# A new order of the on-chip buffers, without the unused one in front, in a hybrid decoder layer

## The chip, the cores and the metric

The kernel runs on one core of a Trainium2 chip. The metric is the device time in microseconds of one execution, as the median over several runs. TensorE does the matrix products, VectorE (DVE) and ScalarE (ACT) the elementwise work, GpSimd (POOL) a few small operations, and SyncE (SP) issues most of the DMAs. SBUF is the on-chip memory with 128 partitions, in which all buffers of this text lie; PSUM holds the results of TensorE in eight banks.

## The reference

One pre-norm decoder layer on 256 positions of width 1,024, with 16 heads of 64. Half of the heads use block-sparse attention (with 256 positions there is one block, so it is plain causal attention), the other half a mixture of three dilated windows. Cut to what matters:

```python
h = rmsnorm(x, attn_norm)
qkv = jnp.einsum('bsd,de->bse', h, w_in).reshape(B, S, 3, N_HEADS, HEAD_DIM)
q, k, v = rope(qkv[:, :, 0]), rope(qkv[:, :, 1]), qkv[:, :, 2]
o_moba = moba_attention(q[:, :, :a], k[:, :, :a], v[:, :, :a])
o_dil = dilated_mixture(q[:, :, a:], k[:, :, a:], v[:, :, a:])
mixed = jnp.concatenate([rmsnorm(o_moba, moba_out_norm), rmsnorm(o_dil, dil_out_norm)], axis=-1)
x = x + jnp.einsum('bse,ed->bsd', mixed, w_out)
h = rmsnorm(x, ffn_norm)
g = jnp.einsum('bsd,df->bsf', h, w_gate)
u = jnp.einsum('bsd,df->bsf', h, w_up)
x = x + jnp.einsum('bsf,fd->bsd', jax.nn.silu(g) * u, w_down)
return rmsnorm(x, final_norm)
```

## The kernel before

All weights come as blocks of 128 rows by 512 float32 columns, from one array in the order of use. They pass through a ring of twelve slots: raw receives them by DMA (L251, four blocks to a transfer; L258, one or two blocks to a transfer for the first twelve), ScalarE writes their rounded part to w_hi (L546 for two blocks, L552 for one), VectorE the rest to w_lo (L726 and L746). TensorE multiplies each block in three passes (L293, L294, L295): the moving operand is a slot of w_hi or w_lo, with 512 columns, and the stationary operand is a 128x128 piece of the input in two parts, x_hi and x_lo, later o_hi and o_lo, or h_hi and h_lo. There are 48 blocks for q, k and v, 16 for the output projection, and 132 for the feed-forward part, which is walked in 11 chunks of 256 hidden columns (a loop of nine between a first and a last chunk). The table PLAN sets after which block the pieces of the attention are done (turns, scores, probabilities, values, residual).

In the opening SP issues four loads of the transposed input (L248, into o_sb under the name xT) between the first seven loads of weights (L258). ScalarE scales the input into x_hi (L585), VectorE makes x_lo (L743), and each block of weights is split as soon as it has come. At the end VectorE adds the last product to xs (L913) and multiplies with the final gain (L905), ScalarE sums the squares (L577), GpSimd makes the inverse root (L947, L948), ScalarE scales rot (L706), and SP stores rot in four pieces (L284).

A buffer is made by a call of sb(name, shape, type). The buffers are laid one after the other in the order of these calls, each rounded up to 32 bytes, from byte 16,512 of every partition on. In this version the first is front, 480 float32 wide, which no instruction uses; behind it come the large buffers, and the small ones at the end:

```python
        sb("front", [P, FRONT_W])
        raw = sb("raw", [P, RING, NB])
        w_hi = sb("w_hi", [P, RING, NB], f32r)
        w_lo = sb("w_lo", [P, RING, NB], f32r)
        x_hi = sb("x_hi", [P, KT, SEQ], f32r)
```

Of the kernel before, what the change touches and what calls it, by code (L numbers as in the profile page):

```python
# [21 lines left out]
SEQ, D_MODEL, HEAD_DIM, D_FF = 256, 1024, 64, 2816  # L22
EPS = 1e-6
MEAN_SCALE = D_MODEL ** -0.5
P = 128
SH = SEQ // P
KT = D_MODEL // P
NB = 512
# [8 lines left out]
FC = 256  # L37
NCH = D_FF // FC
FT = FC // P
# [20 lines left out]
C_END = C_MASK + 2 * MASK_W  # L60

G_ATTN, G_MIX, G_FFN, G_END = 0, KT, 2 * KT, 3 * KT

FRONT_W = 480

# [56 lines left out]
def build(nc, x, x_turned, weights, gains, final_norm, table, out):  # L124
    f32, f32r, bf16 = mybir.dt.float32, mybir.dt.float32r, mybir.dt.bfloat16
    ALU, ACT = mybir.AluOpType, mybir.ActivationFunctionType
    ctx = ExitStack()
    with ctx:
        def sb(name, shape, dt=f32):
            return ctx.enter_context(nc.sbuf_tensor(name, shape, dt))  # L130
# [1 line left out]
        def sem(name):  # L132
            return ctx.enter_context(nc.semaphore(name))


        sb("front", [P, FRONT_W])
        raw = sb("raw", [P, RING, NB])
        w_hi = sb("w_hi", [P, RING, NB], f32r)
        w_lo = sb("w_lo", [P, RING, NB], f32r)
        x_hi = sb("x_hi", [P, KT, SEQ], f32r)  # L140
        x_lo = sb("x_lo", [P, KT, SEQ], f32r)
        o_hi = sb("o_hi", [P, KT, SEQ], f32r)
        o_lo = sb("o_lo", [P, KT, SEQ], f32r)
        h_hi = sb("h_hi", [P, FT * SH, P], f32r)
        h_lo = sb("h_lo", [P, FT * SH, P], f32r)
        hid = sb("hid", [P, SH, FC])
        silu = sb("silu", [P, SH, FC])
        xs = sb("xs", [P, SH, D_MODEL])
        gain_out = sb("gain_out", [P, D_MODEL])
        scaled = sb("scaled", [P, 2, NB])  # L150
        rot = sb("rot", [P, 2, SH, GW])
        rope_a = sb("rope_a", [P, GW])
        rope_b = sb("rope_b", [P, GW])
        vals = sb("vals", [P, 2, SH, GW])
# [3 lines left out]
        probs = sb("probs", [P, 4, NB])  # L158
        probsT = sb("probsT", [P, 2, NB])
        o_sb = sb("o_sb", [P, 2, SH, GW])  # L160
        junk = sb("junk", [P, D_MODEL], bf16)
        warm = sb("warm", [P, NB], bf16)
        rotary = sb("rotary", [P, SH, 2 * HEAD_DIM])
        tab = sb("tab", [P, C_END])
        neg_max = sb("neg_max", [P, 2, SH, GH])
        sums = sb("sums", [P, 2, SH, GH])
        rsums = sb("rsums", [P, 2, SH, GH])
        gain = sb("gain", [P, G_END])
        warm_out = sb("warm_out", [P, 2])
        ssq = sb("ssq", [P, 10])  # L170
        ssq2 = sb("ssq2", [P, 10])
        msq = sb("msq", [P, 10])
        rstd = sb("rstd", [P, 10])
        neg_half = sb("neg_half", [P, 10])
        normed = rot[:]

        xT = o_sb[:].rearrange("p g s (a t) -> p (g s a) t", t=SEQ)

        bank = [ctx.enter_context(nc.psum_tensor(f"bank{i}", [P, NB], f32)) for i in range(8)]

# [845 lines left out]
```

## Time and profile before

| What | us |
|---|---|
| median of 3 runs | 319.38 |
| lowest and highest run | 319.23, 319.52 |
| the profiled execution, its own time | 319.38 |
| its span, first to last instruction | 317.6 |

| Engine | busy us | share of the span | instructions |
|---|---|---|---|
| TensorE, matmul (PE) | 307.6 | 97% | 1518 |
| TensorE, weight load (PEld) | 252.9 | 80% | 1518 |
| VectorE (DVE) | 194.9 | 61% | 295 |
| ScalarE (ACT) | 161.5 | 51% | 270 |
| GpSimd (POOL) | 8.6 | 3% | 24 |

The profile is of one execution. Busy time is that in which an engine has an instruction of the program under way; matmuls overlap, so a busy TensorE is not one at its peak, and the distance between the starts of two matmuls says more than the length of one. The chain of waits follows the work that ended last back from the last instruction, at each step to what released it. Idle time is put down to what ended it. The granted clock is the share of full speed that TensorE had.

### The profile page before, as it was taken

The numbers are of one execution on the slowest core, as the hardware profiler recorded it, in microseconds if no ns is written. First come the engines' busy times: TensorE is split into PE (matmuls) and PEld (weight loads), VectorE is DVE, ScalarE is ACT, GpSimd is POOL, SyncE is SP. The second block draws the span as 40 slices with busy tenths as digits, with TensorE's granted clock in tenths as the row PEclk, the third lists the DMA queues.
The fourth block names the chain that finished last, engine by engine and source line by source line (L and its number), as shares of the span: only waits on it lengthen the run. The fifth ranks groups of instructions, "written<-read, shape, count | busy, mean of one in ns | idle before, by whom it ended". The sixth has DMA issues, their size and how long they took to land.

```text
span 317.6 us, 4349 instructions
## 1 busy us (share of the span) xinstructions
PE 307.6 (97%) x1518; PEld 252.9 (80%) x1518; DVE 194.9 (61%) x295; ACT 161.5 (51%) x270; POOL 8.6 (3%) x24
## 2 busy tenths in 40 slices
PE   7799999999999999999999999999999999999991
PEld 3588878888888888888888888888888888888881
DVE  3678987688987767847263555546372818182625
ACT  4785667527378148836262534536353536162424
POOL 0001000000000000200000000000000000000002
PEclk9999999999999999999999999999999999999999
DMA  6996653432433316485536271808182736351003
GB/s 205 383 415 263 216 187 130 132 133 89 176 134 133 134 24 241 151 314 194 204 137 259 91 305 41 350 13 334 54 290 106 270 126 262 134 215 50 0 2 132
DMA packets 9660, 55.82 MB, mean 176 GB/s; under 512 B 1200, under 2 KB 1328, under 8 KB 3760
## 3 DMA queue, kind: packets, MB, share of 16 engines
q1 hardware_dynamic: 9360, 55.12, 47.0%
q10 hardware_dynamic: 288, 0.54, 0.4%
q8 instruction: 8, 0.13, 0.2%
q14 instruction: 4, 0.03, 0.0%
HBM read 54.60 MB, written 1.05 MB: 175 GB/s over the span
## 4 chain that ended last, share of the span: by engine, by line
PE 94%; DMA 3%; SPq 1%; ACT 1%; DVE 0%; POOLq 0%; issue 0%; POOL 0%
PE bank L293 28%; PE bank L295 28%; PE bank L294 27%; PE bank L368 3%; DMA raw<-in_weights 3%; PE bank L352 2%; PE bank L463 2%; PE bank L320 1%; PE bank L338 1%; PE bank L341 1%; PE bank L378 1%; PE bank L303 1%; SPq L258 0%; SPq L248 0%; PE bank L343 0%; PE bank L342 0%
## 5 line engine op out<-in xcount | busy, mean ns | idle before, releaser
L546 ACT ACTIVATE w_hi<-raw 128x1024 fp32r<-128x1024 f32 x94 | 96.9, 1054 | 46.9 <-PE bank L295 41.8
L726 DVE TENSOR_TENSOR w_lo<-raw,w_hi 128x1024 fp32r<-128x1024 f32 x94 | 111.5, 1219 | 7.3 <-ACT w_hi L546 7.3
L293 PE MATMUL bank<-w_hi,x_hi 128*128 128x512 f32 x272 | 108.9, 401 | 2.3 <-DVE w_lo L746 2.3
L295 PE MATMUL bank<-w_hi,x_lo 128*128 128x512 f32 x272 | 106.3, 391 | 0.0
L294 PE MATMUL bank<-w_lo,x_hi 128*128 128x512 f32 x272 | 106.0, 390 | 0.0
L293 PEld LDWEIGHTS bank<-w_hi,x_hi 128*128 128x128 f32 x272 | 51.1, 188 | 14.0 <-DVE w_lo L746 4.0
L295 PEld LDWEIGHTS bank<-w_hi,x_lo 128*128 128x128 f32 x272 | 51.1, 188 | 11.0
L294 PEld LDWEIGHTS bank<-w_lo,x_hi 128*128 128x128 f32 x272 | 51.2, 188 | 9.8
L875 DVE TENSOR_TENSOR h_lo<-bank,h_hi 128x512 fp32r<-128x512 f32 x10 | 6.9, 692 | 66.5 <-ACT h_hi L666 66.5
L293 PE MATMUL bank<-w_hi,h_hi 128*128 128x512 f32 x80 | 31.2, 390 | 0.0
L295 PE MATMUL bank<-w_hi,h_lo 128*128 128x512 f32 x80 | 31.1, 389 | 0.0
L294 PE MATMUL bank<-w_lo,h_hi 128*128 128x512 f32 x80 | 31.1, 389 | 0.0
L666 ACT ACTIVATE h_hi<-bank 128x512 fp32r<-128x512 f32 x10 | 6.0, 598 | 47.4 <-PE bank L463 47.4
L630 ACT ACTIVATE probs<-probs,neg_max 128x128 f32<-128x128 f32 (+1 forms) x32 | 14.1, 443 | 7.9 <-DVE neg_max L806 7.9
L295 PEld LDWEIGHTS bank<-w_hi,h_lo 128*128 128x128 f32 x80 | 15.0, 188 | 3.1
L294 PEld LDWEIGHTS bank<-w_lo,h_hi 128*128 128x128 f32 x80 | 15.0, 188 | 3.1
L293 PEld LDWEIGHTS bank<-w_hi,h_hi 128*128 128x128 f32 x80 | 15.0, 188 | 3.1
L293 PE MATMUL bank<-w_hi,o_hi 128*128 128x512 f32 x40 | 16.4, 411 | 0.0
L870 DVE SCALAR_TENSOR_TENSOR hid<-bank,rstd,silu 128x256 f32<-128x256 f32 x22 | 10.0, 483 | 9.4 <-ACT silu L661 9.3
L295 PE MATMUL bank<-w_hi,o_lo 128*128 128x512 f32 x40 | 15.6, 391 | 0.0
L294 PE MATMUL bank<-w_lo,o_hi 128*128 128x512 f32 x40 | 15.6, 390 | 0.0
L368 PEld LDWEIGHTS bank<-vals,probsT 128*128 128x128 f32 x96 | 12.2, 191 | 0.9
(76 smaller groups left out, 242.3 us busy)
## 6 DMA issues: line engine op xcount, KB each, us to landing
raw<-in_weights SPq DMA_DIRECT2D x46, 1024.0 KB, 4.8
raw<-in_weights SPq DMA_DIRECT2D x5, 512.0 KB, 9.2
o_sb<-in_x_turned SPq DMA_DIRECT2D x4, 256.0 KB, 7.0
xs<-in_x SPq DMA_DIRECT2D x2, 512.0 KB, 9.1
out<-rot SPq DMA_DIRECT2D x4, 256.0 KB, 2.0
raw<-in_weights SPq DMA_DIRECT2D x2, 256.0 KB, 4.1
gain_out<-in_final_norm ACTq DMA_DIRECT2D x1, 512.0 KB, 6.1
tab<-in_table SPq DMA_DIRECT2D x1, 384.0 KB, 8.6
```

The costliest lines, as they stand in the source:

```text
L293: pe.matmul(dst, a_hi, w1, start=first, stop=False)
L294: pe.matmul(dst, a_hi, w2, start=False, stop=False)
L295: return pe.matmul(dst, a_lo, w1, start=False, stop=last)
L352: ins = pe.transpose(bank[6][:, i * P:(i + 1) * P], probs[:, T % 4, i * P:(i + 1) * P], ident)
L368: ins = pe.matmul(bank[7][:, head * HEAD_DIM:(head + 1) * HEAD_DIM], probsT[:, T % 2, at:at + P], vals[:, g, b, head * HEAD_DIM:(head + 1) ...
L463: ins = pe.transpose(bank[6][:, (t * SH + s) * P:(t * SH + s + 1) * P], hid[:, s, t * P:(t + 1) * P], ident)
L546: act.activation(w_hi[:, slot:slot + 2, :], raw[:, slot:slot + 2, :], ACT.Copy).then_inc(hi_ready, 1)
L630: ins = act.activation(piece, piece, ACT.Exp, bias=neg_max[:, g, half, head:head + 1], scale=-1.0, accum_out=sums[:, g, half, head:head + 1])
L666: act.activation(dst, bank[6][:], ACT.Copy).then_inc(ht_hi, 1)
L726: dve.tensor_tensor(w_lo[:, slot:slot + 2, :], raw[:, slot:slot + 2, :], w_hi[:, slot:slot + 2, :].bitcast(f32), ALU.subtract).then_inc(lo ...
L870: dve.scalar_tensor_tensor(hid[:, s, :], bank[4 + s][:, FC:2 * FC], rstd[:, 6 + s:7 + s], silu[:, s, :], ALU.mult, ALU.mult).then_inc(hid_ ...
L875: dve.tensor_tensor(parts[1], bank[6][:], parts[0].bitcast(f32), ALU.subtract).then_inc(ht_lo, 1)
```

## The change

The line with front and its width go, and the calls of sb come in another order. No size, no type, no instruction, no wait and no DMA is changed; the view xT still lies on o_sb and normed on rot. Line numbers behind the list fall by five. The starts that result, in bytes within a partition:

| Buffer | bytes | start before | start after | before, past a multiple of 2,048 | after, past a multiple of 256 |
|---|---|---|---|---|---|
| raw | 24,576 | 18,432 | 16,512 | 0 | 128 |
| w_hi | 24,576 | 43,008 | 41,088 | 0 | 128 |
| w_lo | 24,576 | 67,584 | 65,664 | 0 | 128 |
| xs | 8,192 | 133,120 | 90,240 | 0 | 128 |
| tab | 4,608 | 215,040 | 98,432 | 0 | 128 |
| gain_out | 4,096 | 141,312 | 103,136 | 0 | 224 |
| x_hi | 8,192 | 92,160 | 111,328 | 0 | 224 |
| x_lo | 8,192 | 100,352 | 119,520 | 0 | 224 |
| o_hi | 8,192 | 108,544 | 127,712 | 0 | 224 |
| rot | 8,192 | 149,504 | 144,096 | 0 | 224 |
| probs | 8,192 | 190,464 | 186,080 | 0 | 224 |
| o_sb (and xT) | 8,192 | 202,752 | 198,368 | 0 | 224 |
| hid | 2,048 | 129,024 | 212,096 | 0 | 128 |
| h_hi | 2,048 | 124,928 | 214,144 | 0 | 128 |

The shift by 32 bytes from gain_out on comes from gain, which is 96 bytes wide. After all buffers 1,920 bytes more are free.

```diff
--- before.py
+++ after.py
@@ -60,8 +60,6 @@
 C_END = C_MASK + 2 * MASK_W
 
 G_ATTN, G_MIX, G_FFN, G_END = 0, KT, 2 * KT, 3 * KT
-
-FRONT_W = 480
 
 
 
@@ -132,23 +130,20 @@
         def sem(name):
             return ctx.enter_context(nc.semaphore(name))
 
-
-        sb("front", [P, FRONT_W])
         raw = sb("raw", [P, RING, NB])
         w_hi = sb("w_hi", [P, RING, NB], f32r)
         w_lo = sb("w_lo", [P, RING, NB], f32r)
+        xs = sb("xs", [P, SH, D_MODEL])
+        tab = sb("tab", [P, C_END])
+        gain = sb("gain", [P, G_END])
+        gain_out = sb("gain_out", [P, D_MODEL])
+        scaled = sb("scaled", [P, 2, NB])
         x_hi = sb("x_hi", [P, KT, SEQ], f32r)
         x_lo = sb("x_lo", [P, KT, SEQ], f32r)
         o_hi = sb("o_hi", [P, KT, SEQ], f32r)
         o_lo = sb("o_lo", [P, KT, SEQ], f32r)
-        h_hi = sb("h_hi", [P, FT * SH, P], f32r)
-        h_lo = sb("h_lo", [P, FT * SH, P], f32r)
-        hid = sb("hid", [P, SH, FC])
-        silu = sb("silu", [P, SH, FC])
-        xs = sb("xs", [P, SH, D_MODEL])
-        gain_out = sb("gain_out", [P, D_MODEL])
-        scaled = sb("scaled", [P, 2, NB])
         rot = sb("rot", [P, 2, SH, GW])
+        rotary = sb("rotary", [P, SH, 2 * HEAD_DIM])
         rope_a = sb("rope_a", [P, GW])
         rope_b = sb("rope_b", [P, GW])
         vals = sb("vals", [P, 2, SH, GW])
@@ -158,23 +153,25 @@
         probs = sb("probs", [P, 4, NB])
         probsT = sb("probsT", [P, 2, NB])
         o_sb = sb("o_sb", [P, 2, SH, GW])
-        junk = sb("junk", [P, D_MODEL], bf16)
-        warm = sb("warm", [P, NB], bf16)
-        rotary = sb("rotary", [P, SH, 2 * HEAD_DIM])
-        tab = sb("tab", [P, C_END])
+        normed = rot[:]
+
+        xT = o_sb[:].rearrange("p g s (a t) -> p (g s a) t", t=SEQ)
         neg_max = sb("neg_max", [P, 2, SH, GH])
         sums = sb("sums", [P, 2, SH, GH])
         rsums = sb("rsums", [P, 2, SH, GH])
-        gain = sb("gain", [P, G_END])
+        warm = sb("warm", [P, NB], bf16)
         warm_out = sb("warm_out", [P, 2])
+        junk = sb("junk", [P, D_MODEL], bf16)
+        silu = sb("silu", [P, SH, FC])
+        hid = sb("hid", [P, SH, FC])
+        h_hi = sb("h_hi", [P, FT * SH, P], f32r)
+        h_lo = sb("h_lo", [P, FT * SH, P], f32r)
+
         ssq = sb("ssq", [P, 10])
         ssq2 = sb("ssq2", [P, 10])
         msq = sb("msq", [P, 10])
         rstd = sb("rstd", [P, 10])
         neg_half = sb("neg_half", [P, 10])
-        normed = rot[:]
-
-        xT = o_sb[:].rearrange("p g s (a t) -> p (g s a) t", t=SEQ)
 
         bank = [ctx.enter_context(nc.psum_tensor(f"bank{i}", [P, NB], f32)) for i in range(8)]
```

## Rows read from the trace of the kernel before

**Rows 1.** The page: span, TensorE's busy time, the chain by engine.

```profile
span 317.6 us, 4349 instructions
PE 307.6 (97%) x1518; PEld 252.9 (80%) x1518; DVE 194.9 (61%) x295; ACT 161.5 (51%) x270; POOL 8.6 (3%) x24
...
PE 94%; DMA 3%; SPq 1%; ACT 1%; DVE 0%; POOLq 0%; issue 0%; POOL 0%
```

**Rows 2.** Busy time, clock and DMA by stretch of the span; first the header.

```profile
core 0: us, PE busy (x) PEld busy (x) DVE busy (x) ACT busy (x) POOL busy (x), PEclk, DMA share, GB/s
0.50:5.50 5.00, 4.32 (x10) 1.34 (x10) 0.76 (x2) 2.62 (x5) 0.11 (x1) 1.00 0.57 178
5.50:12.50 7.00, 5.08 (x21) 3.75 (x21) 4.44 (x8) 3.59 (x7) 0.00 (x0) 1.00 0.97 340
15.00:17.00 2.00, 2.00 (x10) 1.65 (x9) 1.93 (x4) 2.00 (x5) 0.00 (x0) 1.00 1.01 424
...
15.00:60.00 45.00, 45.00 (x250) 37.05 (x248) 37.04 (x75) 31.41 (x64) 0.90 (x2) 1.00 0.65 245
130.00:300.00 170.00, 170.00 (x771) 140.69 (x770) 88.21 (x97) 77.62 (x99) 1.97 (x2) 1.00 0.49 182
```

**Rows 3.** Who waited for whom: us in total, times, longest us.

```profile
ACT w_hi L546 <- PE bank L295: 41.8, 28, 1.7
...
PE bank L293 <- DVE w_lo L746: 2.3, 3, 1.3
```

**Rows 4.** The chain in order of time, opening: start us, us, what.

```profile
3.54 9.01 DMA raw<-in_weights
...
12.58 0.64 ACT w_hi L552
...
13.24 0.71 DVE w_lo L746
...
13.99 0.50 PE bank L293
```

**Rows 5.** The same chain, the end of the span.

```profile
311.09 0.70 DVE xs L913
...
314.02 0.72 ACT rot L706
```

**Rows 6.** The page's DMA issues: count, KB each, us to landing.

```profile
raw<-in_weights SPq DMA_DIRECT2D x46, 1024.0 KB, 4.8
...
out<-rot SPq DMA_DIRECT2D x4, 256.0 KB, 2.0
```

**Rows 7.** The page's groups: count, busy us, mean ns, idle before.

```profile
L295 PE MATMUL bank<-w_hi,x_lo 128*128 128x512 f32 x272 | 106.3, 391 | 0.0
...
L295 PE MATMUL bank<-w_hi,h_lo 128*128 128x512 f32 x80 | 31.1, 389 | 0.0
...
L293 PE MATMUL bank<-w_hi,o_hi 128*128 128x512 f32 x40 | 16.4, 411 | 0.0
```

**Rows 8.** TensorE in order of time, in the loop: start us, us.

```profile
150.34 0.39 PE L293 MATMUL bank<-w_hi,h_hi 128*128 128x512 f32 x1
...
153.51 0.39 PE L295 MATMUL bank<-w_hi,h_lo 128*128 128x512 f32 x1
```

**Rows 9.** Instructions on w_lo up to 45 us: duration ns min/median/max.

```profile
L294 PEld LDWEIGHTS bank<-w_lo,x_hi x49: 187/188/192, 6.4 to 44.5; 128*128 128x128 f32 x49
...
L746 DVE TENSOR_TENSOR w_lo<-raw,w_hi x8: 685/690/694, 5.5 to 16.2; 128x512 fp32r<-128x512 f32 x8
```

**Rows 10.** The lines of the two splits over the span, likewise.

```profile
L546 ACT ACTIVATE w_hi<-raw x94: 1042/1052/1075, 15.9 to 295.7; 128x1024 fp32r<-128x1024 f32 x94
...
L726 DVE TENSOR_TENSOR w_lo<-raw,w_hi x94: 1212/1218/1226, 17.0 to 297.8; 128x1024 fp32r<-128x1024 f32 x94
```

**Rows 11.** DMA packets from 5.5 to 12.5 and from 15 to 17 us.

```profile
DMA packets 842, 2.38 MB, mean 340 GB/s; under 512 B 95, under 2 KB 95, under 8 KB 842
...
DMA packets 145, 0.85 MB, mean 424 GB/s; under 512 B 15, under 2 KB 15, under 8 KB 68
```

## The prediction

> **What bounds the kernel now.** I read the shares first, then the chain of waits, then stretches of the span, and last the groups of instructions that touch the moved buffers. TensorE is busy 307.6 of 317.6 us, and 94% of the chain that ended last lies on it; DMA has 3% of that chain [rows 1]. The stretches say where this holds: from 15 to 60 us TensorE is busy 45.00 of 45.00 us, from 130 to 300 us 170.00 of 170.00, while VectorE has 37.04 and 88.21 there, and ScalarE 31.41 and 77.62 [rows 2]. In the list of waits the only time that a matmul of the three passes waits for weights is 2.3 us in 3 waits, all on the single-block subtractions of L746, which belong to the opening [rows 3]. After it neither splits nor loads show up ahead of a matmul.
>
> Two ends are not covered by matmuls. In the opening the chain goes through one load of weights that is issued at 3.54 us and lands 9.01 us later, at 12.55 us, then a copy (0.64) and a subtraction (0.71), and only at 13.99 us do the matmuls start for good [rows 4]. The DMA engines are busy 0.97 of the stretch from 5.5 to 12.5 us and move 340 GB/s there [rows 2]. At the end the chain leaves TensorE at 311.09 us and goes through single operations, the last one ScalarE's scaling at 314.02 us, to a store that lands 2.0 us after its issue [rows 5, 6].
>
> **What the change removes, adds and moves.** Each engine has the same instructions in the same order with the same waits, and each DMA has the same sizes and the same place in its queue. Nothing is removed but 1,920 bytes per partition that nobody used. What differs is the start of each buffer. Before, every large buffer starts at a multiple of 2,048 bytes. After, raw, w_hi, w_lo, xs, tab, hid, h_hi and h_lo start 128 bytes past a multiple of 256, and x_hi, x_lo, o_hi, o_lo, rot, vals, qkT, probs, o_sb and gain_out 224 bytes past one. So the whole question is the price of a start, paid by each instruction or packet that uses one, and where it is paid on the path.
>
> *TensorE.* The three-pass matmuls are 272 + 80 + 40 = 392 of each pass, 1,176 in all [rows 7]. In the loop their starts are regular: 150.34 and 153.51 us are 14 matmuls apart [rows 8], 226.4 ns each for 512 columns at a granted clock of 1.00 (2.4 GHz), so 213.3 ns are columns and about 13 ns are something else. Their weights slot goes through all twelve slots of w_hi and w_lo, while ScalarE and VectorE write other slots and DMA writes raw, and the mean length of the third pass stays at 389 ns with h_lo and 391 with x_lo [rows 7]. The loads of x_hi (128 columns, starting at alternate multiples of 512 bytes) take 187 to 192 ns [rows 9] inside a period of 226, so 35 ns of room hide a longer load. What no row shows is a start that is not a multiple of 256 bytes. Bounds for one matmul: nothing, or the next step that the rows have, the step between these two means, that is +2 ns x 1,176 = +2.4 us; below nothing I come back with the rivals. I take zero, since the number of columns sets the period and the phase of the slot (0 or 512 bytes for x, twelve places for w) leaves no mark on it.
>
> By the Trainium skill, page "SBUF — State Buffer", section "Specifications (TRN2)", SBUF is read in lines of 16 bytes; all new starts are multiples of 32, so by that nothing is added on any engine. No row here has such a start, so the trace doesn't decide it.
>
> *VectorE and ScalarE.* The split of a pair takes 1,042 to 1,075 ns on ScalarE and 1,212 to 1,226 on VectorE over 94 instances each [rows 10]. If every one gained as much as that spread (33 and 14 ns), 94 x 33 = 3.1 us on ScalarE would lie in idle time: its splits wait 41.8 us for TensorE [rows 3]. On the path are about four operations of the opening and six of the end; 10 x 14 ns = 0.14 us is the upper bound, zero the lower. I take zero. If the cover of the splits went, by VectorE falling behind, it would be in the stretch after the opening, where VectorE is busy 37.04 of 45.00 us [rows 2]: 8 us of slack over 45.
>
> *DMA in the opening.* Here the start is paid by packets. The engines are loaded to 0.57 of 5.0 us and 0.97 of 7.0 us, 2.85 + 6.8 = 9.6 us of work ahead of the critical landing, and a slower packet passes straight into it. Bounds: nothing, because no byte is added; or what cutting the data finer costs in this trace. From 5.5 to 12.5 us there are 842 packets for 2.38 MB (2.8 KB each) at 340 GB/s, from 15 to 17 us, there are 145 for 0.85 MB (5.9 KB each) at 424 GB/s [rows 2, 11]. An off-grid start can at worst cut each packet once more, into twice as many, which is the step between these two: 424/340 - 1 = 25% of 9.6 us, +2.4 us. I take a value near the lower end, +0.15 us (1.5% of 9.6): the additional cut makes a short piece, not a halving, and part of the 25% is the ramp of the queues.
>
> The Trainium skill, page "DMA: Bandwidth & Descriptors", section "How a descriptor splits into AXI transactions", says that a transaction must begin at a multiple of 256 bytes and that the bytes ahead of an unaligned start still cost beats of 32. For o_sb (224 bytes ahead, 7 beats on the 64 of 2,048 bytes) that is 11%, for the single blocks of raw 6%, for its pairs 3%; over the bytes of the opening about 6% of 9.6 us, an estimate of +0.6 us, and a total of 320.0. The trace has only aligned starts, so the row neither supports nor denies it; it is the second rival below.
>
> *DMA later.* The ring's loads of 1,024 KB land 4.8 us after issue [rows 6], and no matmul waits for one. A slower packet only eats idle time of the queue, until loads took a whole ring longer. *The store* of four pieces reads rot, now 224 bytes off: 2.0 us to landing [rows 6]; if the same 1.5% holds, +0.03.
>
> **Sum.** The profiled execution took 319.38 us, which is the median of the three runs too: 317.6 of span and 1.8 around it. 319.38 + 0 (TensorE) + 0 (splits) + 0.15 (opening) + 0.03 (store) = 319.56, so 319.6 us. A comparison of this kernel can tell about 0.2%, 0.64 us, from no change.
>
> **The rivals.** *First, matmuls take longer (slower).* If the 13 ns beyond the columns contain a fetch of the operand whose length depends on where its row starts, then each of the 1,176 matmuls pays. One TensorE cycle (0.42 ns at 2.4 GHz) is +0.5 us, 1 ns is +1.2 us (320.6), 2 ns +2.4 (321.8). It decides from 0.54 ns a matmul on. For it: TensorE is the chain, and nothing would hide this. Against it: an extremely even period over twelve slots and three operands. Chance 0.17.
>
> *Second, the opening's packets pay more (slower).* The same mechanism as my small term, at 5 to 25% of 9.6 us: +0.5 to +2.4 us, at 10% it is 320.4. It decides from 7% (0.64 us) on. For it: engines at 0.97, and a chain that goes through them. Against it: the bytes stay the same. Chance 0.16, a third of it within 0.2%.
>
> *Third, the old starts collide (faster).* With every buffer on the same multiple, streams of TensorE, VectorE, ScalarE and DMA might meet in the same part of the memory, and x_hi, h_hi and o_sb now lie elsewhere relative to the w buffers. If this freed 1 ns of a matmul, the result would be 319.38 - 1.2 = 318.2 us. Against it: raw, w_hi and w_lo keep their distance to each other, and VectorE needs 1,218 ns for 1,024 columns and 690 for 512 [rows 9, 10], 1.03 ns a column, the same with and without other traffic; 424 GB/s of DMA beside full TensorE [rows 2] leaves no sign of a quarrel. Chance 0.11.
>
> *Fourth, nothing at all happens:* the unused buffer and the order don't matter, 319.4 us. I count this to the forecast, since 0.2 us can't be told from it.
>
> **How the numbers follow.** Forecast (0 to +0.5 us, nothing elsewhere) 0.56, first rival 0.17, second 0.16, third 0.11. Faster by over 0.2%: the third rival and a little noise, 0.11. Slower: the first (0.15 of it beyond 0.64 us), two thirds of the second (0.11) and 0.03 of the forecast's edge, 0.29. Same: the rest, 0.60. The range leaves out the third rival's 318.2 and the far ends of the first and second (from 2 ns a matmul, from 17% of the opening): 319.0 to 321.0.
>
> **What would show each step.** Matmuls of the loop 226 ns apart and group means of the third pass at 389 and 391 ns mean that TensorE doesn't care; any shift of the means, or of the 170.00 us loop stretch's count, speaks for the first rival. The start of the unbroken matmuls (13.99 us) and the landing of the load at 12.55 show the opening's term directly: later by 0.15 by my sum, by 0.5 or more by the second rival. VectorE's 1,218 and ScalarE's 1,052 ns show the price of a start on those engines, which should not reach the span. I am wrong if the time from 14 to 311 us changes by more than 0.3 us, or if the opening moves by over 0.6.

## The result, and the profile after

The changed kernel takes 325.07 us (324.78 to 325.24, 4 runs) against 319.45 us of the kernel before in the same session (319.23 to 319.55, 4 runs): a ratio of 1.0178, 95% interval 1.0158 to 1.0199. I had forecast 319.6 us and no difference that can be told; it is slower by 5.6 us.

The page of the changed kernel, its span, engines and chain (to be held against [rows 1]; its lines behind the list stand three lower, not five as the section on the change has it, so that L293, L294 and L295 are now L290, L291 and L292):

```profile
span 323.4 us, 4349 instructions
PE 313.2 (97%) x1518; PEld 253.4 (78%) x1518; DVE 195.4 (60%) x295; ACT 162.0 (50%) x270; POOL 8.5 (3%) x24
...
PE 95%; DMA 2%; ACT 1%; SPq 1%; DVE 0%; POOLq 0%; issue 0%; POOL 0%
```

TensorE has the same 1,518 instructions and is busy 5.6 us longer, the span is 5.8 us longer. VectorE and ScalarE gain 0.5 us each. The loop stretch, with the columns of [rows 2]:

```profile
130.00:300.00 170.00, 170.00 (x759) 138.18 (x758) 85.94 (x93) 76.63 (x98) 1.87 (x2) 1.00 0.50 182
```

The loop stretch from 130 to 300 us holds 759 instructions of TensorE where it held 771, with the engine busy throughout and the granted clock at 1.00 (2.4 GHz) in both. So TensorE does not wait more there, and the clock is the same; each matmul takes longer. In order of time, in the loop, first before and then after:

```profile
161.01 0.40 PE L293 MATMUL bank<-w_hi,x_hi 128*128 128x512 f32 x1
...
163.75 0.39 PE L293 MATMUL bank<-w_hi,x_hi 128*128 128x512 f32 x1
```

```profile
162.98 0.39 PE L290 MATMUL bank<-w_hi,x_hi 128*128 128x512 f32 x1
...
167.20 0.39 PE L290 MATMUL bank<-w_hi,x_hi 128*128 128x512 f32 x1
```

From 162.98 to 167.20 us there are 18 matmuls on x: 234.4 ns each. Before, 12 matmuls on x from 161.01 to 163.75 us were 228.3 ns apart (the 226.4 of [rows 8] is a step between matmuls on h, so it is not the number to compare with). Over the whole kernel the mean step between neighbouring matmuls on x went from 227.9 to 234.0 ns, and between those on h from 226.8 to 228.4. The groups of the page (against [rows 7]: count, busy us, mean ns of one):

```profile
L290 PE MATMUL bank<-w_hi,x_hi 128*128 128x512 f32 x272 | 110.4, 406 | 2.4 <-DVE w_lo L743 2.4
L292 PE MATMUL bank<-w_hi,x_lo 128*128 128x512 f32 x272 | 107.7, 396 | 0.0
L291 PE MATMUL bank<-w_lo,x_hi 128*128 128x512 f32 x272 | 107.7, 396 | 0.0
...
L290 PE MATMUL bank<-w_hi,h_hi 128*128 128x512 f32 x80 | 31.4, 392 | 0.0
L291 PE MATMUL bank<-w_lo,h_hi 128*128 128x512 f32 x80 | 31.3, 391 | 0.0
L292 PE MATMUL bank<-w_hi,h_lo 128*128 128x512 f32 x80 | 31.1, 389 | 0.0
...
L290 PE MATMUL bank<-w_hi,o_hi 128*128 128x512 f32 x40 | 16.6, 415 | 0.0
```

The means of before that [rows 7] does not hold are from the same groups of its page. With x_hi and x_lo the means of the three passes go from 401, 390 and 391 to 406, 396 and 396 ns: 272 x (5 + 6 + 5) = 4.4 us. The o matmuls rise from 411, 390 and 391 to 415, 396 and 397: 40 x 16 = 0.6 us. The h matmuls rise by 2, 2 and 0: 80 x 4 = 0.3 us. Together 5.3 of the 5.8 us, with means that are rounded to 1 ns over 1,176 matmuls. From 130 to 300 us the median length of the third pass with x_lo is 397 ns, and it was 389, while with h_lo it stays at 389 (duration in ns, min/median/max):

```profile
L292 PEld LDWEIGHTS bank<-w_hi,x_lo x165: 187/188/192, 130.9 to 299.7; 128*128 128x128 f32 x165
L292 PE MATMUL bank<-w_hi,x_lo x165: 391/397/400, 131.1 to 299.9; 128*128 128x512 f32 x165
...
L292 PE MATMUL bank<-w_hi,h_lo x72: 387/389/391, 151.2 to 293.2; 128*128 128x512 f32 x72
```

The weight loads themselves still take 188 ns.

The loss does not need another engine. Shortly before the end there is a stretch in which VectorE, ScalarE and GpSimd do nothing and no DMA moves data, in the kernel before and in the changed one (columns of [rows 2]):

```profile
304.50:307.00 2.50, 2.50 (x12) 2.07 (x12) 0.00 (x0) 0.00 (x0) 0.00 (x0) 1.00 0.00 0
```

```profile
310.10:312.60 2.50, 2.50 (x12) 2.03 (x11) 0.00 (x0) 0.00 (x0) 0.00 (x0) 1.00 0.00 0
```

In it six matmuls on o take from 305.45 to 306.81 us before, 226.7 ns each, and from 311.04 to 312.44 us after, 233.3 ns each:

```profile
305.45 0.39 PE L293 MATMUL bank<-w_hi,o_hi 128*128 128x512 f32 x1
...
306.81 0.39 PE L293 MATMUL bank<-w_hi,o_hi 128*128 128x512 f32 x1
```

```profile
311.04 0.39 PE L290 MATMUL bank<-w_hi,o_hi 128*128 128x512 f32 x1
...
312.44 0.40 PE L290 MATMUL bank<-w_hi,o_hi 128*128 128x512 f32 x1
```

The other terms did not move by anything that can be told. The opening's chain with the start of the matmul that was at 13.99 us before (against [rows 4]), and the end's chain (against [rows 5]):

```profile
2.60 6.98 DMA raw<-in_weights
...
11.01 0.50 PE bank L290
```

```profile
14.05 0.50 PE L290 MATMUL bank<-w_hi,x_hi 128*128 128x512 f32 x1
```

```profile
316.86 0.70 DVE xs L910
```

The last addition starts 6.5 us ahead of the end of the span, as before (317.6 - 311.09, 323.4 - 316.86). In the opening the chain now goes through a load that is issued earlier, and through an earlier matmul (11.01 us); the run no_front below, whose time is that of before, has such a chain too. The later matmul, at which the chain of before joined TensorE at 13.99 us, starts at 14.05 us. The DMA engines move 349 GB/s from 5.5 to 12.5 us, where it was 340. The splits keep their durations (against [rows 10]):

```profile
L543 ACT ACTIVATE w_hi<-raw x94: 1041/1052/1074, 16.1 to 301.1; 128x1024 fp32r<-128x1024 f32 x94
...
L723 DVE TENSOR_TENSOR w_lo<-raw,w_hi x94: 1211/1218/1226, 17.1 to 303.2; 128x1024 fp32r<-128x1024 f32 x94
```

### The profile page after: what moved, and what is told of

It is laid out like the page before. It is cut to its first block, busy times and chain, and to the rows that moved or that the text cites. A ratio compares the mean times of both kernels' runs of the same rounds, so it can differ in the third digit from the quotient of the medians.

```text
span 323.4 us, 4349 instructions
## 1 busy us (share of the span) xinstructions
PE 313.2 (97%) x1518; PEld 253.4 (78%) x1518; DVE 195.4 (60%) x295; ACT 162.0 (50%) x270; POOL 8.5 (3%) x24
## 4 chain that ended last, share of the span: by engine, by line
PE 95%; DMA 2%; ACT 1%; SPq 1%; DVE 0%; POOLq 0%; issue 0%; POOL 0%
PE bank L290 28%; PE bank L291 28%; PE bank L292 28%; PE bank L365 3%; DMA raw<-in_weights 2%; PE bank L349 2%; PE bank L460 1%; PE bank L317 1%; PE bank L335 1%; PE bank L338 1%; PE bank L375 1%; PE bank L300 1%; PE bank L339 0%; PE bank L340 0%; POOLq L126 0%; SPq L255 0%
## 5 line engine op out<-in xcount | busy, mean ns | idle before, releaser
L290 PE MATMUL bank<-w_hi,x_hi 128*128 128x512 f32 x272 | 110.4, 406 | 2.4 <-DVE w_lo L743 2.4
L292 PE MATMUL bank<-w_hi,x_lo 128*128 128x512 f32 x272 | 107.7, 396 | 0.0
L291 PE MATMUL bank<-w_lo,x_hi 128*128 128x512 f32 x272 | 107.7, 396 | 0.0
L290 PEld LDWEIGHTS bank<-w_hi,x_hi 128*128 128x128 f32 x272 | 51.2, 188 | 15.5 <-DVE w_lo L743 4.1
L292 PEld LDWEIGHTS bank<-w_hi,x_lo 128*128 128x128 f32 x272 | 51.2, 188 | 12.4
L291 PEld LDWEIGHTS bank<-w_lo,x_hi 128*128 128x128 f32 x272 | 51.3, 189 | 10.9
L290 PE MATMUL bank<-w_hi,h_hi 128*128 128x512 f32 x80 | 31.4, 392 | 0.0
L291 PE MATMUL bank<-w_lo,h_hi 128*128 128x512 f32 x80 | 31.3, 391 | 0.0
L292 PE MATMUL bank<-w_hi,h_lo 128*128 128x512 f32 x80 | 31.1, 389 | 0.0
L290 PEld LDWEIGHTS bank<-w_hi,h_hi 128*128 128x128 f32 x80 | 15.0, 188 | 3.3
L292 PEld LDWEIGHTS bank<-w_hi,h_lo 128*128 128x128 f32 x80 | 15.0, 188 | 3.3
L291 PEld LDWEIGHTS bank<-w_lo,h_hi 128*128 128x128 f32 x80 | 15.0, 188 | 3.1
L290 PE MATMUL bank<-w_hi,o_hi 128*128 128x512 f32 x40 | 16.6, 415 | 0.0
L292 PE MATMUL bank<-w_hi,o_lo 128*128 128x512 f32 x40 | 15.9, 397 | 0.0
L291 PE MATMUL bank<-w_lo,o_hi 128*128 128x512 f32 x40 | 15.8, 396 | 0.0
```

The lines of the kernel that those rows point to most:

```text
L290: pe.matmul(dst, a_hi, w1, start=first, stop=False)
L291: pe.matmul(dst, a_hi, w2, start=False, stop=False)
L292: return pe.matmul(dst, a_lo, w1, start=False, stop=last)
```

## The experiments

What has to be explained: matmuls whose stationary operand is x or o pay, those with h hardly, although both stream from the same w_hi and w_lo. The first theories are a start of the stationary operand that is bad in itself (A), a bad start of the moving operand (B), and the order of the buffers (C). In the changed kernel x_hi starts 224 bytes past a multiple of 256 and h_hi 128 past one, as w_hi does. Each experiment changes starts only. For each I show the third pass on x_lo and on h_lo from the groups of its page (line, operands, count, busy us, mean ns); before they are 391 and 389 [rows 7].

**The unused buffer taken out, the order kept (no_front).** From the kernel before:

```diff
@@ -136 +135,0 @@
-        sb("front", [P, FRONT_W])
```

> The kernel before with the unused front buffer taken out and nothing else: every large buffer then starts 128 bytes past a multiple of 2,048. Theory A (the stationary operand's start decides: a weight load from a start that is not a multiple of 64 bytes costs its matmul about 6 ns): 319.4 to 319.8 us, matmuls with x_hi stay near 228 ns apart, at most 1 or 2 ns more as h_hi shows at 128 in the changed kernel. Theory B (the moving operand's start, w_hi and w_lo at 128 past a multiple of 2,048, decides): 325 us. Theory C (it is the new order, that is the distance between buffers, not the phase of a start): 319.4 us.

319.4 us, ratio 0.9995 (0.9979 to 1.0011).

```profile
L294 PE MATMUL bank<-w_hi,x_lo 128*128 128x512 f32 x272 | 106.3, 391 | 0.0
...
L294 PE MATMUL bank<-w_hi,h_lo 128*128 128x512 f32 x80 | 31.1, 389 | 0.0
```

All starts are 128 bytes past a multiple of 2,048, and nothing is lost. That half of the change is free, and theory B falls: w_hi at 128 is no worse than at 0, with x at 128 too.

**The new order with the buffer in front (order_front).** From the changed kernel:

```diff
+        sb("front", [P, 480])
         raw = sb("raw", [P, RING, NB])
```

> The new order with the unused front buffer put back: raw, w_hi, w_lo, xs, tab and h_hi start at a multiple of 256 bytes again, x_hi, x_lo, o_hi and o_lo at 96 past one (32 past a multiple of 64). Theory A: 325 us, matmuls with x_hi about 234 ns apart, with h_hi 227. Theory B: 319.4 us. Theory C: 325 us.

324.97 us, ratio 1.0155 (1.0117 to 1.0194). All of the loss comes with the order, and none with taking out the front buffer. Two of the 272 matmuls on x_lo lie in the opening and took 0.63 us each, which adds almost 2 ns to their mean:

```profile
L293 PE MATMUL bank<-w_hi,x_lo 128*128 128x512 f32 x272 | 108.2, 398 | 0.0
...
L293 PE MATMUL bank<-w_hi,h_lo 128*128 128x512 f32 x80 | 31.1, 389 | 0.0
```

**Only x and o moved by 32 bytes, in the old order (x32).**

```diff
@@ -139,0 +140 @@
+        sb("pad_x", [P, 8])
@@ -143,0 +145 @@
+        sb("pad_h", [P, 504])
```

> The kernel before with 32 bytes of padding ahead of x_hi and 2,016 behind o_lo, so that only x_hi, x_lo, o_hi and o_lo start 32 bytes off and all others stay on multiples of 2,048. Theory A: 936 matmuls load one of these as weights, 936 x 6 ns = 5.6 us more, 325.0 us, and h matmuls unchanged at 227 ns. Theory B and theory C: 319.4 us.

323.64 us, ratio 1.0121 (1.0083 to 1.0159): 4.3 us for 936 matmuls, 4.6 ns each, without any new order. Theory C falls: it is the phase, that is where a start lies within 2,048 bytes, and not the order or the distance in the large. The x matmuls pay, the h matmuls next to nothing:

```profile
L297 PE MATMUL bank<-w_hi,x_lo 128*128 128x512 f32 x272 | 107.6, 395 | 0.0
...
L297 PE MATMUL bank<-w_hi,h_lo 128*128 128x512 f32 x80 | 31.2, 390 | 0.0
```

**32 bytes behind gain, in the new order (gain_pad).** From the changed kernel:

```diff
         gain = sb("gain", [P, G_END])
+        sb("pad_gain", [P, 8])
```

> The changed kernel with 32 bytes of padding behind gain: x_hi, x_lo, o_hi and o_lo come back to a multiple of 256 bytes, while h_hi and h_lo go from 128 to 160 past one; w_hi and w_lo stay at 128. Theory A: matmuls with x_hi back to about 228 ns, those with h_hi and h_lo (240 of them) up to 234: 319.5 + 240 x 6 ns = 321.0 us. Theory B and theory C: 325 us.

324.84 us, ratio 1.0156 (1.0119 to 1.0194). This is the run that broke theory A, which said 321.0; theories B and C said 325, but had fallen by no_front and x32. x_hi is at a multiple of 256 again, and its matmuls still pay; h_hi went from 128 to 160 past one, and now pays too:

```profile
L293 PE MATMUL bank<-w_hi,x_lo 128*128 128x512 f32 x272 | 108.1, 397 | 0.0
...
L293 PE MATMUL bank<-w_hi,h_lo 128*128 128x512 f32 x80 | 31.6, 395 | 0.0
```

What x (0) and h (160) have in common here is that both differ from w_hi, which is at 128; what h had in the changed kernel (128), and x in the run without the front buffer (128), is that they agree with it. So the fourth theory: the difference between the starts of the moving and the stationary operand decides (D). The pieces of x, o and h lie 512 bytes apart and the slots of w 2,048, so a difference of the starts stays the same for all of them, past 512.

**Only the weights ring (raw, w_hi and w_lo) moved by 32 bytes (w32).**

```diff
@@ -136,0 +137 @@
+        sb("pad_w", [P, 8])
@@ -139,0 +141 @@
+        sb("pad_x", [P, 504])
```

> The kernel before with raw, w_hi and w_lo moved by 32 bytes (pads of 32 and 2,016 bytes around them), all other large buffers on multiples of 2,048. Theory A (a stationary operand's own start decides): 319.4 us, since x_hi, o_hi and h_hi did not move. Theory D (the difference between the starts of the moving and the stationary operand decides; a multiple of 512 is free, 32, 96 and 128 past one cost about 5 to 6 ns a matmul): all 1,176 matmuls pay, 319.4 + 1,176 x 5 ns = 325.3 us, h matmuls at 232 to 234 ns as well.

325.49 us, ratio 1.0195 (1.0178 to 1.0212), where theory D said 325.3 and theory A 319.4. x_hi, o_hi and h_hi stay on multiples of 2,048 (they lie one step of 2,048 further on), and all 1,176 matmuls pay, 6.2 us / 1,176 = 5.3 ns each:

```profile
L297 PE MATMUL bank<-w_hi,x_lo 128*128 128x512 f32 x272 | 107.4, 395 | 0.0
...
L297 PE MATMUL bank<-w_hi,h_lo 128*128 128x512 f32 x80 | 31.6, 395 | 0.0
```

**Everything moved by 32 bytes (all32).**

```diff
-FRONT_W = 480
+FRONT_W = 488
```

> The kernel before with the unused front buffer 32 bytes wider, so that every large buffer starts 32 bytes past a multiple of 2,048 and all differences stay. Theory A: x_hi and the others start off a multiple of 64, 324 to 325.5 us, matmuls 233 ns apart. Theory D: 319.4 us, matmuls 227 to 228 ns apart.

319.33 us, ratio 1.0004 (0.9995 to 1.0014). Starts that are 32 past a multiple of 64 cost nothing in the total, as long as all have them:

```profile
L295 PE MATMUL bank<-w_hi,x_lo 128*128 128x512 f32 x272 | 106.3, 391 | 0.0
...
L295 PE MATMUL bank<-w_hi,h_lo 128*128 128x512 f32 x80 | 31.1, 389 | 0.0
```

**The new order with its phases put right (order_phase).** From the changed kernel:

```diff
@@ -140,0 +141 @@
+        sb("pad_x", [P, 360])
@@ -166,0 +168 @@
+        sb("pad_h", [P, 408])
```

> The new order with 1,440 bytes of padding ahead of x_hi and 1,632 ahead of h_hi, so that x_hi, x_lo, o_hi, o_lo, h_hi and h_lo start 128 bytes past a multiple of 2,048 as w_hi and w_lo do; o_sb, probs and vals are at 1,152 past one, hid and silu at 544. Theory D: 319.4 us, matmuls with x_hi 228 ns apart. Theory C (the order itself): 325 us.

319.38 us, ratio 1.0003 (0.9994 to 1.0013). The change's order costs nothing once x, o and h agree with w. hid, which short matmuls turn with the unit matrix in tab, is 32 bytes past a multiple of 256 there and tab 128, and the total shows no price for it.

```profile
L294 PE MATMUL bank<-w_hi,x_lo 128*128 128x512 f32 x272 | 106.2, 390 | 0.0
...
L294 PE MATMUL bank<-w_hi,h_lo 128*128 128x512 f32 x80 | 31.1, 389 | 0.0
```

**The period (x256_h64).**

```diff
@@ -139,0 +140 @@
+        sb("pad_x", [P, 64])
@@ -143,0 +145 @@
+        sb("pad_h", [P, 464])
@@ -145,0 +148 @@
+        sb("pad_hid", [P, 496])
```

> The kernel before with x_hi, x_lo, o_hi and o_lo 256 bytes past a multiple of 2,048 and h_hi and h_lo 64 past one, w_hi and w_lo on it. Theory D with a period of 256 bytes: x matmuls free (227 to 228 ns), the 240 h matmuls pay 5 ns, 320.6 us. Theory D with a period of 512 bytes: both pay, 319.4 + 936 x 5 + 240 x 5 ns = 325.3 us. Theory A: 319.4 us, as all starts are multiples of 64.

321.17 us (2 runs), ratio 1.0062 (1.0042 to 1.0082). A difference of 256 is free, one of 64 is not: the x matmuls stand at 391 as before, and the h matmuls pay 7 ns. What counts is the difference past a multiple of 256 bytes. 240 x 7 ns = 1.7 us, close to the measured 1.9; I had said 1.2, from 5 ns.

```profile
L298 PE MATMUL bank<-w_hi,x_lo 128*128 128x512 f32 x272 | 106.4, 391 | 0.0
...
L298 PE MATMUL bank<-w_hi,h_lo 128*128 128x512 f32 x80 | 31.6, 396 | 0.0
```

**Which read meets which?** While a matmul streams, the weights of the next one are loaded: in the loop of before a matmul starts at 155.10 us and takes 0.39 us, and the load for the next one starts at 155.10 us too and takes 0.19. Two theories go on from theory D: the stream meets its own weights (E), or the load of the next (F). The run xlo64 moves x_lo and o_lo alone, from the kernel before:

```diff
@@ -140,0 +141 @@
+        sb("pad_a", [P, 16])
@@ -141,0 +143 @@
+        sb("pad_b", [P, 496])
@@ -142,0 +145 @@
+        sb("pad_c", [P, 16])
@@ -143,0 +147 @@
+        sb("pad_d", [P, 496])
```

> The kernel before with x_lo and o_lo alone 64 bytes off, all other operands of the three passes on multiples of 2,048. By theory D 312 matmuls meet a difference, 319.4 + 312 x 6 ns = 321.2 us, either way; the question is which ones. Theory F (a matmul's moving read meets the load of the NEXT matmul's weights): the second pass, under which x_lo is loaded, is the long one, so the step from L294 to L295 is 233 ns and that from L295 to L293 stays at 227 to 228. Theory E (a matmul's moving read meets its OWN weights): the step from L295 to L293 is 233 ns, that from L294 to L295 stays at 227. (Lines as in the kernel before; padding lines shift them.)

322.02 us, ratio 1.0084 (1.0067 to 1.0101), 2.6 us where both theories said 1.8. The groups are the first, the third and the second pass; before they are 401, 391 and 390:

```profile
L297 PE MATMUL bank<-w_hi,x_hi 128*128 128x512 f32 x272 | 108.8, 400 | 2.2 <-DVE w_lo L750 2.2
L299 PE MATMUL bank<-w_hi,x_lo 128*128 128x512 f32 x272 | 107.8, 396 | 0.0
L298 PE MATMUL bank<-w_lo,x_hi 128*128 128x512 f32 x272 | 106.6, 392 | 0.0
```

The third pass, which has x_lo as its own weights, rises by 5 ns, the second, under which x_lo is loaded, by 2. (h_lo stays on a multiple of 2,048 here.) That speaks for E, but not cleanly. The run lo64 makes the streamed and the loaded operand agree at every moment:

```diff
@@ -138,0 +139 @@
+        sb("pad_w", [P, 16])
@@ -139,0 +141 @@
+        sb("pad_x", [P, 48])
@@ -140,0 +143 @@
+        sb("pad_a", [P, 16])
@@ -141,0 +145 @@
+        sb("pad_b", [P, 48])
@@ -142,0 +147 @@
+        sb("pad_c", [P, 16])
@@ -143,0 +149 @@
+        sb("pad_d", [P, 48])
@@ -144,0 +151 @@
+        sb("pad_e", [P, 16])
@@ -145,0 +153 @@
+        sb("pad_f", [P, 48])
```

> The kernel before with w_lo and x_lo, o_lo, h_lo all 64 bytes past a multiple of 256, w_hi and x_hi, o_hi, h_hi on one. In the second pass w_lo streams with x_hi as its own weights while x_lo is loaded for the third; in the third w_hi streams with x_lo as its own weights while the next x_hi is loaded. Theory F: at every moment the streamed and the loaded operand agree past 256, so nothing is lost: 319.4 us, all steps 227 to 228 ns. Theory E: the second and third passes, 784 matmuls, meet a difference of 64: 319.4 + 784 x 6 ns = 324.1 us.

322.72 us, ratio 1.0104 (1.0087 to 1.0121). Theory F falls, since by it nothing was to be lost: 3.3 us are. Theory E said 4.7, all of it on the second and third pass. By the means these rise by 3 and 1 ns, while the first, whose own operands agree, rises by 4:

```profile
L301 PE MATMUL bank<-w_hi,x_hi 128*128 128x512 f32 x272 | 110.0, 405 | 2.6 <-DVE w_lo L754 2.6
L302 PE MATMUL bank<-w_lo,x_hi 128*128 128x512 f32 x272 | 106.9, 393 | 0.0
L303 PE MATMUL bank<-w_hi,x_lo 128*128 128x512 f32 x272 | 106.6, 392 | 0.0
```

So the price of a matmul doesn't hang on its own two operands alone, and theory E falls too. Two more runs move one part each, first w_lo alone (wlo64):

```diff
@@ -138,0 +139 @@
+        sb("pad_w", [P, 16])
@@ -139,0 +141 @@
+        sb("pad_x", [P, 496])
```

> The kernel before with w_lo alone 64 bytes off. Only the second pass streams from it: its own weights (x_hi, o_hi, h_hi) and the weights loaded meanwhile (x_lo, o_lo, h_lo) both differ from it by 64. If a difference to the matmul's own weights costs a and one to the weights loaded meanwhile costs b, with a + b = 6.3 ns (h matmuls in the run with h at 64), and the two add up: 392 x 6.3 ns = 2.5 us more, 321.9 us. If instead the cost hangs on a phase that changes from one instruction to the next, w_lo brings two changes in each three matmuls as x_lo alone did (8.9 ns per three): 392 x 8.9 = 3.5 us, 322.9 us.

323.88 us, ratio 1.0138 (1.0121 to 1.0155). Both expectations are too low (321.9 and 322.9). One buffer of the four that the passes on x use is off, and it costs 4.4 us, almost three quarters of what w32 cost with both:

```profile
L295 PE MATMUL bank<-w_hi,x_hi 128*128 128x512 f32 x272 | 109.8, 404 | 2.3 <-DVE w_lo L748 2.3
L296 PE MATMUL bank<-w_lo,x_hi 128*128 128x512 f32 x272 | 107.1, 394 | 0.0
L297 PE MATMUL bank<-w_hi,x_lo 128*128 128x512 f32 x272 | 107.1, 394 | 0.0
```

The rise is shared out over all three passes (3, 4 and 3 ns), although the third streams from w_hi with x_lo as its weights, both on a multiple of 256. Then x_hi and o_hi alone (xhi64):

```diff
@@ -139,0 +140 @@
+        sb("pad_x", [P, 16])
@@ -140,0 +142 @@
+        sb("pad_a", [P, 48])
@@ -141,0 +144 @@
+        sb("pad_b", [P, 16])
@@ -142,0 +146 @@
+        sb("pad_c", [P, 48])
@@ -143,0 +148 @@
+        sb("pad_d", [P, 384])
```

> The kernel before with x_hi and o_hi alone 64 bytes off, x_lo, o_lo and the h buffers on a multiple of 256. Counted per three passes of x and o (312 of them): own weights differ in the first and second pass (2a), weights loaded meanwhile differ in the first and third (2b), so 2 x 6.3 = 12.6 ns if costs add up, 312 x 12.6 = 3.9 us, 323.3 us. If the cost hangs on a phase that changes from one instruction to the next, x_hi alone makes as many changes as x_lo alone, and the time is that of the run with x_lo alone, 322.0 us.

323.36 us, ratio 1.0122 (1.0105 to 1.0138), which is the 323.3 of costs that add up; for the run on w_lo such a sum said 321.9 where 323.88 was measured, so I don't take it as shown.

The changed kernel, too, has long matmuls whose own operands agree. Its h buffers agree with w_hi and w_lo past 256, and still the first matmuls on h behind a run of matmuls on x can be long:

```profile
167.90 0.40 PE L290 MATMUL bank<-w_hi,h_hi 128*128 128x512 f32 x1
...
169.75 0.39 PE L292 MATMUL bank<-w_hi,h_lo 128*128 128x512 f32 x1
...
173.15 0.39 PE L292 MATMUL bank<-w_hi,h_lo 128*128 128x512 f32 x1
```

The first eight of these are 231 ns apart, the next fifteen 227. In another chunk, from 151.2 us on, the step is 227 almost at once. So a matmul's time also depends on what ran before it, which can account for the rise of the h groups by 2, 2 and 0 ns.

No run was faster than the kernel before. The one without the front buffer and the two with agreeing phases equal it within their intervals, and the first of them does so with 1,920 bytes of SBUF more.

## Why the prediction was wrong, point by point

- *TensorE, zero.* This is the step that failed, with +2.4 us as its upper bound. Measured: 4 to 6 ns on each of the 936 matmuls with x or o by the group means, 5.0 of the 5.8 us, and 0.3 us on those with h. I wrote that "the phase of the slot (0 or 512 bytes for x, twelve places for w) leaves no mark". The step of 226.4 ns in the rows was one between h matmuls alone, and those on x were 228.3 apart. Above all the rows could not bear the conclusion: all these places are steps of 512 or 2,048 bytes, and the period is 256 (x256_h64), so every one of the 1,176 matmuls had the same phase, and the trace had one sample of it, not twelve. For the same reason the bound of 2 ns, the step from h to x groups, priced something else.
- *The first rival* came nearest: every such matmul takes longer, and nothing hides it. That the time lies in a fetch of the operand is not shown. Its chance of 0.17 and its 1 to 2 ns were too small. Its condition was wrong too: not "where its row starts" decides, as the runs no_front and all32 show at the price of nothing, but the difference between the starts.
- *The third rival* had that variable, where buffers lie relative to each other, and looked at it from the wrong side: the starts before were the good ones.
- *VectorE and ScalarE, zero.* Right: 1,218 and 1,052 ns as medians in both kernels. The room of 35 ns that I counted for a longer weight load was not used, the load stayed at 188 ns.
- *The opening, +0.15, and the second rival.* Neither can be told. The matmul that started at 13.99 us starts at 14.05 in the changed kernel, 13.88 in no_front, 13.39 in all32 and 14.21 in order_phase, and the last three take the time of before; so 0.15 us is too small to be seen there. With raw and o_sb at 128 past a multiple of 256 the run without the front buffer has a ratio of at most 1.0011. By the rule of the Trainium skill (page "DMA: Bandwidth & Descriptors", section "How a descriptor splits into AXI transactions") those starts are 4 beats more on 64 or 128, some 5% of the opening's 9.6 us by the sum that I made ahead, an estimate of +0.45 us and a ratio of 1.0014: no run here shows that cost, and the interval of no_front ends just below it.
- *The other page of the Trainium skill,* "SBUF — State Buffer", section "Specifications (TRN2)", gives lines of 16 bytes, by which starts at multiples of 32 add nothing. For starts taken alone the trace agrees (ratio 1.0004 with everything 32 bytes off). For the operands of one matmul taken together it would have misled: 32 bytes between them cost 4.6 to 5.3 ns.
- *The range,* 319.0 to 321.0, was built on a bound that the rows of before could not give.
- *The store and the end:* nothing moved, 6.5 us from the last addition to the end in both.

What stays open is the mechanism behind it. Shown is that nothing is lost when all moving and stationary buffers of these matmuls agree past 256 bytes, and that most matmuls pay 4 to 7 ns when moving and stationary differ, also with all other engines and the DMA at rest; that a shift of one buffer also lengthens matmuls whose own operands agree; and that neither a meeting with a matmul's own weights alone nor one with the weights loaded meanwhile alone gives the times of xlo64, lo64 and wlo64. Whether matmuls of other widths or types pay was not tried; the trace only has the short ones of the last section.

## What to carry to other kernels

Where TensorE sets the time with float32 operands (f32r in this kernel) in chains of 512-column matmuls, give the moving and the stationary buffers starts that agree past 256 bytes, and check this in the list of addresses after each reordering: here their disagreement cost 1.8%, and rounding up the one odd buffer of 96 bytes gave nothing back (ratio 1.0156), since x_hi then stood at 0 and w_hi at 128; the two pads of order_phase, 3,072 bytes together, gave all of it back. Round addresses are not what counts, and a pad in front moves all and changes nothing. And when a row is regular over many instances, ask first whether these instances differ in what is about to change; twelve slots 2,048 bytes apart are one sample of an address.

## What the runs showed of the hardware

The step from one matmul to the next depends on where its operands lie relative to each other: 228.3 ns between matmuls on x in the loop before and 234.4 in the changed kernel, at a granted clock of 1.00, with unchanged loads of 188 ns. Differences of 32 (x32, w32), 64 (x256_h64), 96 (the changed kernel) and 128 bytes (x in gain_pad) all cost time, 4 to 7 ns in most group means (2 to 8 over all), and where all operands differ by 0 or 256 nothing is lost. The short matmuls of the attention didn't show it: those that turn probs and rot with the unit matrix in tab differ by 96 bytes in the changed kernel and by 0 before, and their means from 60 to 130 us stay at 273 and 272 ns. The group on probs in that stretch, before and after (mean ns behind the comma):

```profile
L352 PE MATMUL bank<-tab,probs 128*128 128x128 f32 x32 | 4.8, 273 | 0.0
```

```profile
L349 PE MATMUL bank<-tab,probs 128*128 128x128 f32 x32 | 4.8, 273 | 0.0
```

ScalarE's and VectorE's splits did not follow the starts: their medians stay at 1,052 and 1,218 ns with raw, w_hi and w_lo at 128 past a multiple of 256.
